# A fused encoder block on eight cores: adaLN modulation computed inside the projection slots

### What does this kernel compute?

```python
mod = jnp.einsum('bd,de->be', jax.nn.silu(c), w_ada) + b_ada      # w_ada: 1024 x 6144
sh1, sc1, g1, sh2, sc2, g2 = jnp.split(mod[:, None, :], 6, axis=-1)

h = rmsnorm(x, norm1_g) * (1 + sc1) + sh1
proj = jnp.einsum('btd,de->bte', h, w_in)                         # w_in: 1024 x 2048
q, k, v, u = jnp.split(proj, [ATT_WIDTH, 2*ATT_WIDTH, 3*ATT_WIDTH], axis=-1)
a = neighborhood_attention(rms(q), rms(k), v, rpb)                # 8 heads of 64, 8x16 window
p = multiscale_pool(u, w_pool, pool_scale)
x = x + g1 * (concat(a, p) @ w_out)

h = rmsnorm(x, norm2_g) * (1 + sc2) + sh2
gate, val = jnp.split(dwconv3(h @ w_up, conv_w, conv_b), 2, axis=-1)
y = x + g2 * ((silu(gate) * val) @ w_down)
```

### What was edited?

w_ada's columns are put in the order shift 1, scale 1, shift 2, scale 2, gate 1, gate 2 on the host. Only the first 2048 columns are loaded (two blocks, one DMA each) and multiplied ahead of the first part; the weights are now the stationary operand, so the result has channels on partitions at once. The other 4096 columns come in eight blocks of 512 columns through four buffers, and their products stand in slots 8, 10, 12, 14, 14, 15, 20 and 24 of the first part. The two gates are turned to rows by one product with an identity in slot 26 and stored from there. w_in is laid out as two halves, (q, k of two head pairs, u) and (q, k of the other two, v), each one DMA with a semaphore of its own, asked for right behind the first two blocks of w_ada. x is asked for ahead of the constants, the memsets of GpSimd stand ahead of its first normalised tile, the tables of the bias are loaded in slots 10 and 15 in the first part, and the barrier of the modulation stage is gone.

```diff
-    win_d = din("w_in", [D, 2048])
+    win_d = din("w_in", [2, D, 1024])
...
-        wada_sb = [abf(64, [8, 1024]), abf(80, [8, 1024])]
-        modrow = [af32(132.25 + 4 * i, [1024]) for i in range(6)]
-        brow = [af32(156.25 + 4 * i, [1024]) for i in range(6)]
-        psF = bank(6, 64)
+        wada1 = [abf(97, [8, 1024]), abf(113.25, [8, 1024])]
+        wada2 = [abf(o, [8, 512]) for o in (175.75, 183.75, 191.75, 82.5)]
+        gsb = af32(91, [256])
+        identf = af32(92.5, [128])
+        bfm = af32(93.5, [96])
+        psF = bank(4, 96)
+        psG = bank(0, 96)
         hTg = [abf(0, [8, 640]), abf(10, [8, 512])]
         xt = [af32(18 + 4 * i, [1024]) for i in range(3)]
         sq = abf(30, [512])
         wpool = abf(31, [4, 128])
-        win = abf(32, [8, 2048])
+        win = [abf(32, [8, 1024]), abf(48, [8, 1024])]
...
+        ADA_BUF = (0, 1, 2, 3, 1, 2, 3, 3)
+        ADA_SLOT = (8, 10, 12, 14, 14, 15, 20, 24)
+
+        def ada_use(i):
+            return 16 * (ADA_BUF[:i].count(ADA_BUF[i]) + 1)
...
+            def mod_product(w, cols, ps_, col):
+                for e in range(cols // 128):
+                    for kc in range(8):
+                        ins = pe.matmul(ps_[:, col + 2 * e:col + 2 * e + 2], lhsT=w[:, kc, e * 128:(e + 1) * 128],
+                                        rhs=scT[:, 2 * kc:2 * kc + 2], start=(kc == 0), stop=(kc == 7))
+                ins.then_inc(p_ada, 1)
+
+            def late_product(i):
+                pe.wait_ge(l_wada2[ADA_BUF[i]], ada_use(i))
+                mod_product(wada2[ADA_BUF[i]], 512, psF if i < 6 else psG, 32 + 8 * i)
+
+            pe.wait_ge(a_scT, 1)
+            for blk in range(2):
+                pe.wait_ge(l_wada1[blk], 16)
+                mod_product(wada1[blk], 1024, psF, 16 * blk)
             pe.wait_ge(l_const, 16 * N_CONST)
-            pe.wait_ge(a_scT, 1)
-            pe.wait_ge(d_setup, 1)
-            for blk in range(6):
-                wb = wada_sb[blk % 2]
-                pe.wait_ge(l_wada[blk % 2], 128 * (blk // 2 + 1))
-                if blk > 0:
-                    pe.wait_ge(d_modrow, blk)
-                for half in range(2):
-                    for kc in range(8):
-                        ins = pe.matmul(bank(half)[0:2, :], lhsT=scT[:, 2 * kc:2 * kc + 2],
-                                        rhs=wb[:, kc, half * 512:(half + 1) * 512], start=(kc == 0), stop=(kc == 7))
-                ins.then_inc(p_ada, 1)
-                if blk in (0, 1, 3, 4):
-                    pe.wait_ge(d_modrow, blk + 1)
-                    fb = (0, 1, 3, 4).index(blk)
-                    for kc in range(8):
-                        c0 = (fb * 8 + kc) * 2
-                        ins = pe.matmul(psF[:, c0:c0 + 2], lhsT=modrow[blk][0:2, kc * 128:(kc + 1) * 128],
-                                        rhs=i2[0:2, :], start=True, stop=True)
-                    ins.then_inc(p_fm, 1)
-            stage_barrier(pe, 1)
...
-                    wcol = (0 if kind == 'q' else 512) + c * 128
+                    wcol = (0 if kind == 'q' else 256) + c % 2 * 128
+                    if half == 0 and c == 2:
+                        pe.wait_ge(l_win[1], 16 * (part + 1))
...
+                        if part == 0 and bh == 0:
+                            pe.wait_ge(d_mod, 2)
...
-                pe.wait_ge(l_win, 128 * (part + 1))
+                pe.wait_ge(l_win[0], 16 * (part + 1))
...
+                        if part == 0 and si in ADA_SLOT[6:8]:
+                            pe.wait_ge(d_hT, n0 + sl.tr)
+                            late_product(ADA_SLOT.index(si))
+                            pe.wait_ge(d_mod, ADA_SLOT.index(si) - 3)
+                        if part == 0 and si == 26:
+                            pe.wait_ge(d_hT, n0 + sl.tr)
+                            pe.wait_ge(d_mod, 4)
+                            pe.wait_ge(d_idf, 1)
+                            pe.matmul(bank(0)[0:32, 0:128], lhsT=modF[:, 64:96], rhs=identf, start=True,
+                                      stop=True).then_inc(p_gT, 1)
+                            pe.wait_ge(d_gT, 1)
                         transposes(sl.tr)
...
+                    if part == 0:
+                        for i in range(6):
+                            if ADA_SLOT[i] == si:
+                                late_product(i)
...
+            act.wait_ge(l_cT, 16)
+            act.activation(out=scT[:], in_=cT[:], func=AF.Silu).then_inc(a_scT, 1)
             act.wait_ge(l_const, 16 * N_CONST)
-            act.activation(out=scT[:], in_=cT[:], func=AF.Silu).then_inc(a_scT, 1)
-            stage_barrier(act, 1)
+            act.wait_ge(d_setup, 1)
...
+                    if part == 0 and t in (12, 16):
+                        act.wait_ge(g_ones, t // 4 - 1)
...
-            for blk in range(6):
-                dve.wait_ge(p_ada, blk + 1)
-                dve.wait_ge(l_brow, 16 * 6)
-                dve.tensor_tensor(out=modrow[blk][0:2, :], in0=ps[0:2, 0:1024], in1=brow[blk][0:2, :],
-                                  op=ALU.add).then_inc(d_modrow, 1)
-            dve.wait_ge(p_fm, 4)
-            dve.tensor_copy(out=modF[:], in_=psF).then_inc(d_setup, 1)
-            dve.wait_ge(d_setup, 3)
-            for which in range(2):
-                scblk = 1 if which == 0 else 3
+            def keep_mod(n, cols, ps_):
+                dve.wait_ge(p_ada, n)
+                dve.tensor_tensor(out=modF[:, cols], in0=ps_[:, cols], in1=bfm[:, cols], op=ALU.add).then_inc(d_mod, 1)
+
+            def shift_scale(which):
                 am = amod[:, which * 16:(which + 1) * 16]
-                dve.tensor_scalar(out=am, in0=modF[:, scblk * 16:(scblk + 1) * 16], scalar1=1.0, scalar2=None,
+                dve.wait_ge(d_mod, 1 + which)
+                dve.tensor_scalar(out=am, in0=modF[:, 32 * which + 16:32 * which + 32], scalar1=1.0, scalar2=None,
                                   op0=ALU.add).then_inc(d_setup, 1)
-                dve.wait_ge(d_setup, 4 + 2 * which)
+                dve.wait_ge(d_setup, 3 + 2 * which)
                 av = am.rearrange("p (k b) -> p k b", b=2)
                 ngv = ng[:, which * 8:(which + 1) * 8].unsqueeze(2).to_broadcast([128, 8, 2])
                 dve.tensor_tensor(out=av, in0=av, in1=ngv, op=ALU.mult).then_inc(d_setup, 1)
-            stage_barrier(dve, 1)
+
+            dve.tensor_copy(out=identf, in_=ident[:]).then_inc(d_idf, 1)
+            keep_mod(2, slice(0, 32), psF)
+            shift_scale(0)
+            dve.wait_ge(d_setup, 4)
...
+                        if part == 0:
+                            keep_mod(8, slice(32, 80), psF)
...
+                    if part == 0 and si == base[2]:
+                        shift_scale(1)
+                    if part == 0 and si == ADA_SLOT[6]:
+                        keep_mod(9, slice(80, 88), psG)
+                    if part == 0 and si == ADA_SLOT[7]:
+                        keep_mod(10, slice(88, 96), psG)
+                    if part == 0 and si == 26:
+                        dve.wait_ge(p_gT, 1)
+                        dve.tensor_copy(out=gsb[0:32, 0:128], in_=bank(0)[0:32, 0:128]).then_inc(d_gT, 1)
...
-            for blk in range(6):
-                if blk >= 2:
-                    pool.wait_ge(p_ada, blk - 1)
-                for kc in range(8):
-                    pool.dma_start(out=wada_sb[blk % 2][:, kc, :],
-                                   in_=wada_v[:, kc, blk * 1024:(blk + 1) * 1024]).then_inc(l_wada[blk % 2], 16)
+            def load_ada(i):
+                if i >= 4:
+                    pool.wait_ge(p_ada, 3 + max(k for k in range(i) if ADA_BUF[k] == ADA_BUF[i]))
+                pool.dma_start(out=wada2[ADA_BUF[i]],
+                               in_=wada_v[:, :, 2048 + 512 * i:2560 + 512 * i]).then_inc(l_wada2[ADA_BUF[i]], 16)
 
             def load_win():
-                for kc in range(8):
-                    pool.dma_start(out=win[:, kc, :], in_=win_v[:, kc, :]).then_inc(l_win, 16)
-
+                for half in range(2):
+                    pool.dma_start(out=win[half], in_=win_v[half]).then_inc(l_win[half], 16)
+
+            for blk in range(2):
+                pool.dma_start(out=wada1[blk], in_=wada_v[:, :, blk * 1024:(blk + 1) * 1024]).then_inc(l_wada1[blk], 16)
             load_win()
-            pool.wait_ge(stage, 4)
...
-                for t in pre[0:2]:
-                    normalise(t)
                 if part == 0:
                     kp = kT.rearrange("p c h (r x) -> p (c h) r x", x=16)
                     pool.memset(kp[:, :, 0:5, :], 0.0)
@@ -1386,17 +1425,36 @@
                         pool.memset(ur[t][0:64, :], 0.0)
                     pool.memset(vaug[0:64, 0:4, :, :], 0.0).then_inc(g_pad, 1)
                     pool.wait_ge(g_pad, 2)
-                    pool.memset(vaug[64:128, 16:20, :, :], 0.0).then_inc(g_pad, 1)
-                    pool.wait_ge(g_pad, 3)
-                pool.memset(vaug[:, :, :, 64:128], 1.0).then_inc(g_ones, 1)
```

(158 more changed lines are left out.)

9 lines of the change are left out of this document (4 added, 5 removed).

### What does the profiler show before the change?

One profiled execution on the slowest core, in us unless ns is written; L12 is line 12 of the kernel. 1 busy time (PEld: TensorE's weight loads), 2 busy tenths in 40 slices (PEclk: granted clock), 3 DMA queues, 4 the chain that ended last, 5 costly groups with the idle time before them and its releaser, 6 DMA issues.

```text
span 1909.8 us, 37795 instructions; the slowest of 8 cores (1892.7 to 1909.8 us)
## 1 busy us (share of the span) xinstructions
PE 1628.7 (85%) x11452; PEld 1052.9 (55%) x11452; DVE 1178.6 (62%) x2548; ACT 975.0 (51%) x2058; POOL 645.6 (34%) x678
## 2 busy tenths in 40 slices
PE   3429988878599999999975898887859999999998
PEld 1115555434467777777743455543436777777774
DVE  0015786745467777777743578774547777777774
ACT  0016777655444444444424578764645444444442
POOL 3244210216353333333335321020635333333333
PEclk9759999969799999999996899995979999999999
DMA  9982222499991011011164223349999101101011
GB/s 125 156 205 78 100 91 94 122 214 252 223 157 46 30 39 45 23 45 42 33 160 152 67 99 110 98 117 213 241 222 166 45 24 46 45 24 45 34 35 45
DMA packets 100189, 196.16 MB, mean 103 GB/s; under 512 B 8838, under 2 KB 54022, under 8 KB 99736
## 3 DMA queue, kind: packets, MB, share of 16 engines
q0 software_dynamic: 64672, 60.04, 23.1%
q1 hardware_dynamic: 35320, 133.71, 20.9%
HBM read 220.18 MB, written 33.57 MB: 133 GB/s over the span
## 4 chain that ended last, share of the span: by engine, by line
PE 60%; DMA 15%; DVE 9%; issue 7%; ACT 6%; POOL 3%; SPq 1%; DVEq 0%; ACTq 0%; POOLq 0%
PE ps L899 27%; PE ps L915 14%; DMA x<-s_arena 7%; PE ps L689 4%; PE ps L673 4%; DMA s_arena<-w_ada 2%; DMA s_arena<-w_down 2%; DVE s_arena L1341 2%; PE ps L760 2%; ACT s_arena L985 2%; DVE ps L1208 2%; PE ps L744 1%; PE ps L632 1%; DVE s_arena L1321 1%; DVE s_arena L1145 1%
## 5 line engine op out<-in xcount | busy, mean ns | idle before, releaser
L899 PE MATMUL ps<-s_arena 128*128 128x258 bf16 x5632 | 681.5, 274 | 8.6 <-SPq L617 4.0
L899 PEld LDWEIGHTS ps<-s_arena 128*128 128x128 bf16 x5632 | 548.9, 98 | 156.9 <-issue 14.5
L1437 POOL TENSOR_TENSOR s_arena<-s_arena 128x256 bf16<-128x256 f32 x352 | 256.9, 730 | 599.1 <-ACT s_arena L1101 569.3
L1321 DVE SCALAR_TENSOR_TENSOR s_arena<-ps,s_convw,s_arena 128x256 f32<-128x256 f32 x704 | 336.9, 479 | 189.2 <-ACT s_arena L1089 186.4
L1089 ACT ACTIVATE s_arena<-ps,s_convb,s_convw 128x256 f32<-128x256 f32 x352 | 198.6, 564 | 472.7 <-PE ps L899 472.5
L1324 DVE SCALAR_TENSOR_TENSOR s_arena<-ps,s_convw,s_arena 128x256 f32<-128x256 f32 x704 | 340.4, 483 | 75.6 <-DVE s_arena L1321 2.8
L915 PE MATMUL ps<-s_arena 128*128 128x512 bf16 x1408 | 367.9, 382 | 19.8 <-DVE s_arena L1341 8.5
L915 PEld LDWEIGHTS ps<-s_arena 128*128 128x128 bf16 x1408 | 134.2, 98 | 136.3 <-issue 47.4
L1093 ACT ACTIVATE s_arena<-ps,s_convb,s_convw 128x256 f32<-128x256 f32 x352 | 196.0, 557 | 4.6 <-POOL s_arena L1437 4.4
L1376 POOL TENSOR_SCALAR s_arena<-s_arena,s_stat 128x1024 bf16<-128x1024 f32 x37 | 105.1, 2842 | 212.7 <-ACT s_stat L950 212.7
L985 ACT ACTIVATE s_arena<-ps 128x360 bf16<-128x360 f32 (+3 forms) x256 | 132.2, 527 | 83.0 <-DVE ps L1208 44.8
(11 more groups left out here) (91 smaller groups left out, 1575.3 us busy)
## 6 DMA issues: line engine op xcount, KB each, us to landing
s_arena<-rpbT SPq DMA_DIRECT2D x64, 640.0 KB, 4.6
s_arena<-w_up POOLq DMA_DIRECT2D x44, 512.0 KB, 43.2
s_arena<-xs SPq DMA_DIRECT2D x37, 512.0 KB, 4.2
s_arena<-xp SPq DMA_DIRECT2D x32, 512.0 KB, 8.2
x<-s_arena SPq DMA_DIRECT2D x32, 512.0 KB, 10.5
s_arena<-x SPq DMA_DIRECT2D x32, 512.0 KB, 3.3
s_arena<-w_ada POOLq DMA_DIRECT2D x48, 256.0 KB, 12.2
s_arena<-w_down POOLq DMA_DIRECT2D x44, 256.0 KB, 22.9
```

The lines of the kernel that those rows point to most:

```text
L899: ins = pe.matmul(bank(2 * st_ + which)[:, 0:258], lhsT=wup2[j // 2][:, kc, which * 256 + j % 2 * 128: which * 256 + j % 2 * 128 + 128], r ...
L1321: dve.scalar_tensor_tensor(out=buf, in0=bank(2 * st_ + w)[:, 0:256], scalar=cw[:, ch, 0:1], in1=buf, op0=ALU.mult, op1=ALU.add).then_inc(d ...
L1437: pool.tensor_tensor(out=G[:, k % GSLOTS, :], in0=cv[st_], in1=sg[st_], op=ALU.mult).then_inc(g_G, 1)
```

### What were the times without the change?

| what | value |
|---|---|
| time, median of 3 runs | 1925.49 us (1921.23 to 1927.16) |
| span of the profiled execution, slowest core | 1909.8 us |
| spans of the 8 cores | 1892.7 to 1909.8 us |
| mean granted TensorE clock of the cores | 0.928 to 0.936 |
| busy in the span: PE, DVE, ACT, POOL | 85%, 62%, 51%, 34% |

### What did the forecast say?

The prediction took the kernel to be bound by its loads until the first projection, with TensorE the bound while the rest of w_ada loads. Sum: 1925 - 82 + 17 + 5 = 1865 us, range 1846 to 1884.

### Faster or slower?

Change in run time: -1.3%.

The changed kernel takes 0.9873 of the time of the kernel before, interval 0.9855 to 0.9891: 24 us faster where 60 were forecast. It took 1897.27, 1898.25 and 1900.28 us, the kernel before 1918.81 to 1927.16 us (median 1921.23). Runs in which a die was at a lower clock and slower (three of the changed kernel) are left out of every comparison and median here.

What follows compares the result with a forecast made beforehand.

Steps and rivals of the forecast that it cites:

- The mechanism that it was built on: Before the first projection: the kernel is bound by its loads, so fewer loads ahead start it earlier, giving back 82 us.
- The step that failed: Slots of the first part: slot 8 begins 34 us behind slot 0, about 80 us from the start, just meeting its block.
- 14 us for 4 MB: Load pace ahead of the first projection, from two 4 MB blocks of w_ada in 28.1 us; 13.5 MB take 47 us.
- a start at 54 us: First projection: 47 us of loads with the start of the queue and the first norm put it at 54 us.
- 82 us for the earlier start: Ahead of the first projection: it moves from 136.22 to 54 us, the gates' store and barrier included; 82 us gained.
- 17 us for the late products: TensorE's added work on the path: 256 matmuls with 128x128 weights at 1.06 us for 16, costing 17 us.
- 5 us for waits on late blocks and VectorE: Slots 8, 20, 24 and 26: waits on late blocks and on VectorE add 5 us.
- The strongest way to the other side: Late loads at half rate, every late product waiting: 16 MB take 112 us, not 56, ending at 1935 us; slower 0.03.

### Why was the prediction wrong?

The direction was right and the size was not: 60 us were forecast (82 gained, 17 for added products, 5 for waits), 24 came. The mechanism that it was built on is there. The first projection moved from 136 to 62.5 us, and the late products (those with the blocks of w_ada that now load while the slots run) stand in slots that TensorE fills: 39.68 of 40 us from 110 to 150 us.

The step that failed is the one that took the pace of the slots from the trace of before: slot 8 began 34 us behind slot 0 there, and was put 34 us behind it again, "so that slot just meets its block". It looked only at the loads that the change moves. In the changed kernel slot 8 began 55.0 us behind slot 0, and the main cause of the missing gain is in that stretch: the 128 KB load of w_pool, asked for by GpSimd at 8.7 us behind w_ada, w_in and four late blocks (24 MB), lands 99.5 us later, and TensorE, whose order puts the first pool product in slot 6, stands for 23.3 us while everything else waits for it. With only that load asked for ahead of the four blocks, the kernel took 1865.5 us where the changed kernel took 1887.5 us on the same chip: 22.0 us. In a pair without the last four blocks it was 23.7 us. In the kernel before this load stood in the same place of the program, but behind a barrier and only w_in in the queue: it landed at most 23.5 us after it was asked for, over 21 us ahead of its reader. The prediction's own pace would have shown a collision, if a smaller one: at 14 us for 4 MB (its figure, from the trace of before) 24 MB take 84 us, while slot 6's pool product stood 27.6 us behind the first projection before (163.81 - 136.22), which from a start at 54 us is 82 us; the tiles of x on the same DMA engines come on top.

The Trainium skill, page "DMA: Bandwidth & Descriptors", section "Two DMAs through the same engine are not ordered", says that within one queue of one DMA engine descriptors start in order. The trace agrees: moved ahead of 8 MB on the same queue, the same load landed at 76.3 us and not at 108.2 us, although the same bytes were asked for in all.

The other terms, one by one:

- 82 us for the earlier start: it is 72 to 74 us. The sum left out the pooling matrices and the constants, which share the engines with w_ada and w_in. With the 1.4 MB of pooling matrices asked for later the first projection began 5.7 us earlier; the other 3 us or so no run takes apart. This miss cost less than it seems: slot 4 then waited 5.4 us for the second half of w_in, and the kernel took 1870.5 us for 1865.5 us, so it gained nothing. The Trainium skill, page "DMA: Bandwidth & Descriptors", section "Issuing engines are not separate DMA queues", has it that loads of all issuing engines run on the same 16 DMA engines and interleave; the 5.7 us agree, as those matrices come from SyncE and w_in from GpSimd.
- 17 us for the late products: mis-sized. A row with matmuls of 128 columns was taken (1.06 us for 16), and the new ones stream 2 columns: 32 take 0.94 us, so eight products are 7.5 us. The error is 9 us in the kernel's favour.
- 5 us for waits on late blocks and VectorE: mis-sized. The block of slot 15 can be asked for only when the product of slot 12 (at 141.1 us) has freed its buffer, and GpSimd does so behind the normalising of a tile, at 149.5 us; it lands at 169 us, beside another block, tables and x, and TensorE waits 11.3 us. Leaving the last four blocks out took that wait away and brought 7.4 us with w_pool's load ahead, 6.8 us without.
- The slots with attention heads (16 and later) had no term, and they grew by 10 us on core 6 (206.3 to 216.3 us from the first scores to the output projection). Late loads are not the reason: without the last four blocks they took 214.2 us. The last two products stand there (1.9 us), with the turn of the gates to rows. TensorE was busy 8.2 us longer at a granted clock of 0.88, where it was 0.93 before, so more of its work ran at the lower of the two levels, 1.2 GHz. Why the clock was lower there stays open.
- The clock wasn't in the sum. It was also granted at 0.61 and 0.78 of full speed in the two stretches with the stalls, and the matmuls behind the first stall took 3.62 us for 1.91 us. No run prices it by itself.
- The strongest way to the other side was that late blocks come at half rate and all products wait. It did not come true for the first four blocks, asked for together: they were there when slots 8 to 14 asked for them. The four later ones, asked for one by one, did take 12.3 to 19.5 us for 2 MB each, where 14 us for 4 MB makes 7 us, and that is the wait of slot 15.

With the terms as measured on core 6: 72 - 23.3 - 11.3 - 5.6 (six products) = 32 us at the first scores, where the profiles differ by 32.4 us, and the 10 us of the slots with heads leave 22 us at the output projection. Behind it lie stages that the change leaves nearly alone and whose length differed by several us between executions: from the first projection of the second part to the last up projection core 6 took 853 us before, 862 and 860 us in two profiles of the changed kernel and 861 us with w_pool ahead, while core 3 took 858 us before and 861 and 854 us in the two of the changed kernel. How much of that is the change's doing isn't settled.

That 1865 us was measured with w_pool's load ahead is not a confirmation of the forecast of 1865 us. The kernel before took 1914 us on that chip and not 1925, so the gain was 50 us (ratio 0.9741) and not 60. Even that hides errors of both signs: the 9 us too many for products stand against 8 to 10 us too few for the start, 6 for the wait in slot 15 and those of the slots with heads.

### What carries over to other kernels?

When loads are moved ahead of a barrier or onto a queue that was short, list every load that is asked for behind them on that queue, also those that the change doesn't touch, and ask of each when its first reader comes: an engine that works in order pays for the last of them in full. A small load belongs ahead of large ones: here the 128 KB ahead of four blocks made none of them late, and the 8 MB ahead of the 128 KB cost 22 us. And a pace that is taken from a trace holds only while every load that its slots read is as early as it was there.

### What did the runs show of the hardware that was not expected?

Pairs of a 128x128 weight load and a matmul of 2 columns took 0.94 us for 32 at full granted clock, 29 ns each, where those with 128 columns took 1.06 us for 16, 66 ns each. From their start to that of the next row it is 0.80 us for the 32 (25 ns each) and 0.89 us for the 16 (56 ns each), though a weight load is listed with 96 ns and such a matmul with 163 ns: the loads overlap one another and the matmuls.

A 128 KB load stood in GpSimd's queue for 99.5 us, while the ten tiles of x of 512 KB that SyncE asked for in the first 100 us landed after 8.4 us in the middle case, 10.3 us at most. The DMA share was 0.94 to 1.10 in that time, the same for both, so the long wait went with the place in GpSimd's queue; asked for 8 MB earlier in it, the same load took 71.0 us.

Single blocks of 2 MB (f32 in DRAM), asked for by GpSimd one at a time beside other loads, took 12.3 to 19.5 us to land, while the kernel before, with its loads queued, got two blocks of 4 MB in 28.1 us.

The chain of waits put the 23 us down to "another core or an unknown queue". The timeline of the waiting engine named the load.
